# Keeping a recurrence's last step in the accumulator banks, and spreading a modulation product over four column tiles

## The chip, the cores and the metric

The kernel runs on one core of a Trainium2 chip. The metric is the device time of one execution in microseconds (us). The core has five engines with queues of their own: TensorE (PE; its weight loads are listed as PEld), VectorE (DVE), ScalarE (ACT), GpSimd (POOL) and SyncE (SP), which here only issues DMA transfers. PE writes to eight PSUM banks of 512 columns on 128 partitions; DVE and ACT read them. Engines wait for one another through semaphores.

## The reference

Two blocks of layers act on 512 tokens of width 1024. The first block has two layers; both are modulated by a vector: `mod = silu(c) @ ada_w[i] + ada_b[i]` (and the same for a context vector) gives shift, scale and gate. Layer 0 is a recurrent mixer. Per head and direction a 64x64 state S passes over the 768 tokens (256 of context, 512 of the sequence), once forwards and once backwards:

```python
sa = einsum("bhvk,bhk->bhv", S, kk_t)
S = S * w_t - sa * (kk_t * a_t) + v_t * k_t
o = einsum("bhvk,bhk->bhv", S, r_t)
```

Layer 1 is a differential attention; the second block adds two layers of mixed attention. Everything is in float32.

## The kernel before

**Chunks and units.** The recurrence is computed in chunks of 64 tokens (class `Scan`, from L1068). Two heads lie on the 128 partitions, 16 heads are taken in four groups of four, and a unit `u` (24 of them, six per group) is one block of 128 tokens in each direction `d` for four heads (two places `p`, two halves `j`): two chunks `c` per direction. The tokens run forwards for one direction (`FWD`) and backwards for the other (`BWD`); the two directions' outputs are added in `oTs`. A token block is written first by one direction and added to by the other (`first`).

**Three parts per unit.** *prepare* (L1196 to L1244 on PE) transposes the unit's arrays and makes its products in PSUM banks 0 and 1, in seven steps; L1240 is its last. *invert* (L1355 to L1420) inverts a triangular matrix per chunk by levels, in 15 steps, in banks 2 and 3 or 4 and 5 (`x = 2 + 2 * (u % 2)`). L1363 is its first step, L1337 and L1352 are its level products, L1327 transposes, L1390 and L1400 steps 13 and 14. DVE turns step 14 into `QG` (L1495): a matrix G that carries the state over a chunk, and Q that reads it. Step 15 (L1408 to L1418) is sixteen groups of four small matmuls; it writes the state terms to the columns 0 to 255 and the output terms to the columns 256 to 511 of the unit's own banks. Then ACT copies the state terms to `H` (L1455), and the output terms go to `oTs`: copied by ACT where a direction is first (L1462), added by DVE where it is later (L1508; where neither is later, L1512 is an instruction that only signals). *chain* (L1529 on PE, L1555 on DVE) carries the state S through the unit in two halves `h`. In each half PE puts the H terms into banks 6 and 7 by two matmuls with an identity (L1539), adds G times S to them (L1545), and multiplies S by Q in the other columns (L1551); DVE makes the new S with a decay factor, by two instructions, one for each 64 partitions (L1566), and adds the outputs to `oTs` by two more (L1576).

**Shapes.** Step 15's matmuls, those of the levels and of the chain are 64x64 tiles: `half(j)` is partitions 0 to 63 or 64 to 127, and a tile's row half is where its operands lie, its column half where its output lies. Each float32 matmul appears as two records, and each record has a weight load of its own.

**Order of the work.** Every engine runs the same interleaving, written by `together` (L1683) and `pace`: in loop `u` it merges chain(u) (two yields and an end, weighted 3), steps 9 to 15 of invert(u+1), steps 1 to 8 of invert(u+2), and prepare(u+3) (7 steps, 11 with a readout), each spread evenly over the loop. So step 15 of unit u+1 comes at the loop's end, followed by step 8 of unit u+2 (L1352) and the last step of prepare (L1240); the next loop begins with L1363. Engines take instructions strictly in this order. A *readout* (L1597 on) normalises a finished group's outputs; of eight pairs of heads six are read out beside prepare, in loops 6, 8, 12, 14, 18 and 20, the last two in the next stage (`Mid`).

**Waits around the change.** Step 1 of unit u (L1363) reuses the banks of unit u-2 and waits until ACT (`a=12`) and DVE (`v=8`) have taken its step 15. Step 15 waits for `QG` (`v=7`), whose source it overwrites. Each chain half waits for S (`ch_s`) and for DVE's output addition (`ch_o`).

**Loads.** SyncE fetches a unit's arrays two units ahead (L1165 on: it waits for prepare(u-2) and for `QG` of unit u-4), and between them the 512 KB pieces of layer 1's modulation matrix into a ring of two (`wm1`), waiting for the product that frees a piece (L524).

**Modulation of layer 1.** Its rows are made inside the recurrence. In each of the units 0 to 11, at step 6 of prepare, PE multiplies two pieces by `s0` (silu of the two vectors, two columns) with 512 moving columns (L543), two rows in turn, to two column places (partitions 64 and 96 of bank 6). After four units two rows are complete: ACT copies them (L554), and at units 4, 8, 12 PE *turns* them by eight small matmuls (L565), DVE adds the bias (L575), and prepare's first step (L1202) waits for that.

Of the kernel before, what the change touches and what calls it, by code (L numbers as in the profile page):

```python
# [34 lines left out]
for _name, _w in (("ident", 128), ("ones", 128), ("blk", 128), ("eps", 8)):  # L35
    CCOLS[_name] = (_n, _w)
    _n += _w
# [10 lines left out]
def constants():  # L48
# [6 lines left out]
    con[:, 384:392] = np.array([1e-6, 1e-5, 64e-5, 1e-12, 0, 0, 0, 0])[None]  # L55
    rc = np.zeros((128, NRC), f)
# [532 lines left out]

class Mix:  # L590
# [477 lines left out]
class Scan:  # L1068
# [5 lines left out]
    def __init__(self, K, c):  # L1074
# [3 lines left out]
        self.room = K.sb(c, "room", [4608])  # L1078
        self.bkv = K.sb(c, "bkv", [2, 2, 3, 2, 2, 64])
        self.mod = Modulation(K, 1, K.sb(c, "wm1", [2, 8, 128]), K.sb(c, "mrow1", [1, 512]),  # L1080
                              [(2 * (u // 4) + x, u % 4) for u in range(12) for x in range(2)],
                              lambda c: (6, 64 + 32 * (c % 2)), False)
# [11 lines left out]
        self.QG, self.H = K.sb(c, "QG", [2, 2, 2, 256]), K.sb(c, "H", [2, 2, 256])  # L1094
# [14 lines left out]
        for u in range(24):  # L1109
            if self.turn(u) is not None:  # L1110
                self.turn_use[u] = len(self.use)
                self.use.append((s.mod_out, self.mod.out0 + self.turn(u) + 2))
# [10 lines left out]
        self.adds = [sum(not self.first(x, d) for x in range(u) for d in range(2)) for u in range(25)]  # L1123

    @staticmethod
    def turn(u):

        return u // 4 * 2 - 2 if u in (4, 8, 12) else None
# [12 lines left out]
    @staticmethod  # L1141
    def tile(u, d):
        return (FWD, BWD)[d][u % 6]

# [43 lines left out]
    def pe_prepare(self, e, u):  # L1188
# [4 lines left out]
        if c is not None:  # L1193
            self.free(e, self.turn_use[u])
            for x in range(2):
                m = self.mod.pe_turn(e, c + x, ps[:, x, 0:8])  # L1196
            m.then_inc(s.pp_mm, 1)
# [50 lines left out]
    def act_prepare(self, e, u):  # L1248
# [15 lines left out]
        if u in (3, 7, 11):  # L1264
            if u > 3:

                e.wait_ge(s.pp_mm, self.turn_use[u - 3] + 1)
            for x in range(2):
                self.mod.act_row(e, u // 4 * 2 + x)
# [6 lines left out]
    def dve_prepare(self, e, u):  # L1276
        s, ps, w, i = self.K.s, self.K.psum, u % 3, self.pp_use[u]
        twice = lambda m: m.unsqueeze(1).to_broadcast([128, 2, m.shape[-1]])
        if self.turn(u) is not None:
            e.wait_ge(s.pp_mm, self.turn_use[u] + 1)  # L1280
            for x in range(2):
                self.mod.dve_out(e, self.turn(u) + x, ps[:, x, 0:8])
# [28 lines left out]
    def iv_at(self, u, a=None, v=None, mm=None):  # L1311

        M, A, V = self.iv[u % 2]
        if a is not None:
            return A, 12 * (u // 2) + a
        if v is not None:
            return V, 8 * (u // 2) + v
# [37 lines left out]
    def pe_invert(self, e, u):  # L1355
# [48 lines left out]
        e.wait_ge(*self.iv_at(u, v=7))  # L1404
        for d, c in QUADS:
            q = blk64(2 * d + c)
            for p, j in TILES:
                e.matmul(ps[half(j), x + p, q], self.bkl[half(p), w, 1, 2 * d + c, j, :], self.vax[half(p), w, 0, 2 * d + c, j, :], start=True,  # L1408
                         stop=False)
            for p, j in TILES:  # L1410
                W2 = self.W[half(p), c, 128 * (2 * d + j) + 64:128 * (2 * d + j) + 128]
                e.matmul(ps[half(j), x + p, q], self.bkl[half(p), w, 2, 2 * d + c, j, :], W2, start=False, stop=True)
            for p, j in TILES:
                e.matmul(ps[half(j), x + p, blk64(4 + 2 * d + c)], self.vax[half(p), w, 0, 2 * d + c, j, :],
                         self.LK[half(p), w, j, blk64(4 + 2 * d + c)], start=True, stop=False)
            for p, j in TILES:
                W2 = self.W[half(p), c, 128 * (2 * d + j) + 64:128 * (2 * d + j) + 128]
                m = e.matmul(ps[half(j), x + p, blk64(4 + 2 * d + c)], W2, self.bkl[half(p), w, 0, 2 * d + c, j, :], start=False,  # L1418
                             stop=True)
# [3 lines left out]
    def act_invert(self, e, u):  # L1423
# [28 lines left out]
        e.wait_ge(*self.iv_at(u, mm=15))  # L1452
        if u >= 2:
            e.wait_ge(s.ch_mm, 2 * (u - 1))
        m = e.activation(self.H[:, u % 2], banks[:, :, 0:256], ACT.Copy)  # L1455
        for d in range(2):
            if self.first(u, d):
                n = self.tile(u, d)
                if u >= 12 and u % 6 == 0 and d == 0:

                    e.wait_ge(*self.use[self.ro_use[2 * (u // 6 - 2) + 1]])
                m = e.activation(self.group(u)[:, :, 128 * n:128 * n + 128], banks[:, :, 256 + 128 * d:384 + 128 * d],  # L1462
                                 ACT.Copy)
        m.then_inc(a, 1)
        yield

    def dve_invert(self, e, u):
# [31 lines left out]
        e.wait_ge(*self.iv_at(u, a=12))  # L1499
        if u:  # L1500

            e.wait_ge(s.ch_o, 2 * self.chained)
            e.wait_ge(*self.iv_at(u - 1, v=8))
        later = [d for d in range(2) if not self.first(u, d)]
        for d in later:
            n = self.tile(u, d)
            o = self.group(u)[:, :, 128 * n:128 * n + 128]
            m = e.tensor_tensor(o, o, banks[:, :, 256 + 128 * d:384 + 128 * d], ALU.add)  # L1508
        if later:
            m.then_inc(v, 1)  # L1510
        else:
            e.nop().then_inc(v, 1)  # L1512
# [12 lines left out]
    def pe_chain(self, e, u):  # L1525
        s, ps, I = self.K.s, self.K.psum, self.K.ident
        S, Q, G, H = self.S, self.QG[:, u % 2, :, 0], self.QG[:, u % 2, :, 1], self.H[:, u % 2]
        e.wait_ge(*self.iv_at(u, a=12))
        e.wait_ge(*self.iv_at(u, v=7))  # L1529
        for h in range(2):  # L1530
            z = 2 * u + h
            sc = z % 2
            if z:
                e.wait_ge(s.ch_s, z)
                e.wait_ge(s.ch_o, z)
            if u % 6 == 0 and h == 0:
                e.wait_ge(s.s_set, u // 6 + 1)
            for j in range(2):
# [3 lines left out]
            for p, d in QUADS:  # L1542
# [4 lines left out]
            low = 0 if self.tile(u, 0) < self.tile(u, 1) else 1  # L1547
            for p, d in QUADS:
                c = h if d == 0 else 1 - h
                for j in range(2):  # L1550
                    m = e.matmul(ps[half(j), 6 + j, blk64(4 + 2 * (d ^ low) + p)], S[half(j), sc, 2 * p + d, :],  # L1551
                                 Q[half(j), p, blk64(2 * d + c)], start=True, stop=True)
# [3 lines left out]
    def dve_chain(self, e, u):  # L1556
        s, ps, S = self.K.s, self.K.psum, self.S
        o = self.group(u).rearrange("x p (q t) -> x q p t", t=64)
        for h in range(2):
# [3 lines left out]
            for j in range(2):  # L1563
                a, b = 2 * self.tile(u, 0) + h, 12 + 2 * self.tile(u, 1) + 1 - h
                pc = self.K.pcA[half(j), 2 * (u // 6):2 * (u // 6) + 2, a:b + 1:b - a]
                m = e.tensor_tensor(S[half(j), 1 - sc].rearrange("x (p d) v -> x p d v", p=2),  # L1566
                                    ps[half(j), 6 + j, 0:256].rearrange("x (p d v) -> x p d v", p=2, d=2),
# [1620 lines left out]
```

## Time and profile before

| what | value |
|---|---|
| device time, median of 3 runs | 2525.03 us (2523.11 to 2528.29) |
| span of the profiled execution | 2537.7 us |
| PE busy in it | 2172.6 us (86%) |
| DVE, ACT, POOL busy | 1354.0, 1152.3, 681.8 us |
| recurrence | about 507 to 1212 us of the span |

The profile is of one execution on the chip. The span goes from the first to the last instruction of the program; the page shows no time around it, and it is longer than the timed runs by 0.5%. In a timeline row the columns are: start and length in us, engine, line, operation, out<-in, shape, count of records merged, and in brackets how long the engine was idle before it and what ended that. L12 is line 12 of the kernel before.

### The profile page before, as it was taken

The numbers are of one execution on the slowest core, as the hardware profiler recorded it, in microseconds if no ns is written. First come the engines' busy times: TensorE is split into PE (matmuls) and PEld (weight loads), VectorE is DVE, ScalarE is ACT, GpSimd is POOL, SyncE is SP. The second block draws the span as 40 slices with busy tenths as digits, with TensorE's granted clock in tenths as the row PEclk, the third lists the DMA queues.
The fourth block names the chain that finished last, engine by engine and source line by source line (L and its number), as shares of the span: only waits on it lengthen the run. The fifth ranks groups of instructions, "written<-read, shape, count | busy, mean of one in ns | idle before, by whom it ended". The sixth has DMA issues, their size and how long they took to land.

```text
span 2537.7 us, 59405 instructions
## 1 busy us (share of the span) xinstructions
PE 2172.6 (86%) x25764; PEld 1625.2 (64%) x25764; DVE 1354.0 (53%) x2324; ACT 1152.3 (45%) x1933; POOL 681.8 (27%) x412
## 2 busy tenths in 40 slices
PE   8799999288888888887789999996888987898888
PEld 2587777067766767676667666663666665666666
DVE  1357878434444455454345666664356663466752
ACT  2466767233333334343335454543355553355552
POOL 0334443200001011011433222222443332433332
PEclk9899999589998899998989999997999998999998
DMA  7215453652332222312313111111222221222222
GB/s 259 71 59 170 132 159 117 179 147 78 100 105 75 68 63 51 78 43 71 135 56 108 51 50 54 55 42 43 90 75 83 67 67 66 67 79 76 63 67 67
DMA packets 156163, 221.37 MB, mean 87 GB/s; under 512 B 84480, under 2 KB 109312, under 8 KB 155136
## 3 DMA queue, kind: packets, MB, share of 16 engines
q1 hardware_dynamic: 144800, 174.32, 22.4%
q0 software_dynamic: 9952, 40.11, 5.2%
q8 instruction: 204, 3.34, 0.5%
q10 hardware_dynamic: 1152, 3.15, 0.3%
q14 instruction: 55, 0.45, 0.1%
HBM read 164.84 MB, written 42.21 MB: 82 GB/s over the span
## 4 chain that ended last, share of the span: by engine, by line
PE 59%; DVE 15%; ACT 11%; issue 8%; POOL 4%; DMA 2%; SPq 0%; ACTq 0%; DVEq 0%; POOLq 0%
PE ps L257 8%; PE ps L259 7%; PE ps L258 7%; PE ps L1337 3%; PE ps L543 3%; PE ps L1327 2%; PE ps L1352 2%; PE ps L2257 2%; PE ps L396 2%; PE ps L2794 2%; PE ps L2217 1%; PE ps L2771 1%; PE ps L1202 1%; ACT p L2277 1%; DVE s L921 1%
## 5 line engine op out<-in xcount | busy, mean ns | idle before, releaser
L242 POOL TENSOR_TENSOR wbl<-wb,wbh 128x1024 fp32r<-128x1024 f32 x128 | 309.4, 2418 | 661.3 <-ACT wbh L237 657.5
L257 PE MATMUL ps<-hTh,wah 128*128 128x512 f32 (+1 forms) x512 | 180.6, 353 | 17.3 <-POOL wal L242 10.8
L257 PE MATMUL ps<-hT2h,wbh 128*128 128x512 f32 x416 | 180.2, 433 | 10.7 <-POOL wbl L242 10.5
L258 PE MATMUL ps<-hTl,wah 128*128 128x512 f32 (+1 forms) x512 | 174.9, 342 | 0.0
L259 PE MATMUL ps<-hTh,wal 128*128 128x512 f32 (+1 forms) x512 | 174.7, 341 | 0.0
L257 PE MATMUL ps<-hT1h,wbh 128*128 128x512 f32 (+1 forms) x432 | 169.0, 391 | 3.1 <-POOL hT1l L2398 3.1
L344 POOL TENSOR_TENSOR ro<-ro 128x256 f32<-128x256 f32 (+1 forms) x12 | 11.9, 993 | 586.7 <-DVE ro L328 586.7
L237 ACT ACTIVATE wbh<-wb 128x1024 fp32r<-128x1024 f32 x128 | 134.6, 1052 | 69.5 <-PE ps L1936 43.5
L259 PE MATMUL ps<-hT2h,wbl 128*128 128x512 f32 x416 | 164.5, 395 | 0.0
L258 PE MATMUL ps<-hT2l,wbh 128*128 128x512 f32 x416 | 163.9, 394 | 0.0
L242 POOL TENSOR_TENSOR wal<-wa,wah 128x1024 fp32r<-128x1024 f32 x34 | 102.2, 3008 | 219.2 <-ACT wah L237 219.2
L259 PE MATMUL ps<-hT1h,wbl 128*128 128x512 f32 (+1 forms) x432 | 157.1, 364 | 0.0
L258 PE MATMUL ps<-hT1l,wbh 128*128 128x512 f32 (+1 forms) x432 | 156.9, 363 | 0.0
L1439 ACT ACTIVATE DE<-ps 128x512 f32<-128x512 f32 x96 | 57.3, 597 | 212.7 <-PE ps L1337 212.7
L1487 DVE COPY_PREDICATED Y<-rc,ps 128x512 f32<-128x512 int32 x120 | 86.1, 736 | 116.2 <-ACT DE L1439 84.0
L257 PEld LDWEIGHTS ps<-hTh,wah 128*128 128x128 f32 x512 | 99.7, 195 | 41.9 <-issue 17.5
L258 PEld LDWEIGHTS ps<-hTl,wah 128*128 128x128 f32 x512 | 99.8, 195 | 10.9 <-issue 1.4
L259 PEld LDWEIGHTS ps<-hTh,wal 128*128 128x128 f32 x512 | 99.7, 195 | 10.6
L2277 ACT ACTIVATE p<-ps,st,rqa 128x768 f32<-128x768 f32 x64 | 63.5, 992 | 92.0 <-DVE st L2321 91.0
L257 PEld LDWEIGHTS ps<-hT2h,wbh 128*128 128x128 f32 x416 | 78.8, 189 | 39.4 <-POOL wbl L242 14.5
L257 PEld LDWEIGHTS ps<-hT1h,wbh 128*128 128x128 f32 x432 | 82.2, 190 | 28.2 <-issue 10.5
L2860 DVE TENSOR_SCALAR pc<-pc,stc 128x256 f32<-128x256 f32 (+3 forms) x128 | 90.5, 707 | 4.5
(410 smaller groups left out, 5612.6 us busy)
## 6 DMA issues: line engine op xcount, KB each, us to landing
wb<-in_w_in SPq DMA_DIRECT2D x56, 512.0 KB, 3.5
s_str_dram<-s POOLq DMA_DIRECT2D x48, 576.0 KB, 8.7
wm<-in_ada SPq DMA_DIRECT2D x48, 512.0 KB, 4.5
bkv<-s_str_dram SPq DMA_DIRECT2D x96, 192.0 KB, 3.3
wa<-in_rw_in SPq DMA_DIRECT2D x34, 512.0 KB, 4.4
wb<-in_da_in SPq DMA_DIRECT2D x32, 512.0 KB, 3.4
ARI<-s_str_dram SPq DMA_DIRECT2D x96, 128.0 KB, 3.4
wb<-in_w_out SPq DMA_DIRECT2D x16, 512.0 KB, 3.5
```

The costliest lines, as they stand in the source:

```text
L237: e.activation(self.hi[:, n % 2], self.raw[:, n % 3], ACT.Copy).then_inc(self.K.s.w_hi, 1)
L242: e.tensor_tensor(self.lo[:, n % 2], self.raw[:, n % 3], self.hi[:, n % 2].bitcast(F32), ALU.subtract).then_inc(self.K.s.w_lo, 1)
L257: e.matmul(z, wh[:, k, :], hi[:, k, a:b], start=k == 0, stop=False)
L258: e.matmul(z, wh[:, k, :], lo[:, k, a:b], start=False, stop=False)
L259: m = e.matmul(z, wl[:, k, :], hi[:, k, a:b], start=False, stop=k == 7)
L396: m = e.matmul(self.K.psum[:, self.banks[j], 0:b - a], self.K.ones, self.rows[k % self.n][:, a:b], start=k == 0, stop=k == 7)
L543: m = e.matmul(self.row(c)[0], K.s0[:, 2 * kk + d, :], rows[:, d, :], start=kk + d == 0, stop=kk + d == 4)
L1337: m = e.matmul(ps[half(h), x + c, blk64(2 * d + q)], self.L[half(c), w, j, blk64(2 * d + p)], rhs, start=True, stop=True)
L1439: e.activation(self.DE[:, u % 2, 1 - l % 2, :, 256:512], banks[:, :, 256:512], ACT.Copy).then_inc(a, 1)
L1487: e.copy_predicated(self.Y[:, l - 1], twice(self.mY[l - 1]), banks[:, :, 0:256]).then_inc(v, 1)
L2277: e.activation(self.p[cc][z % 3][:, :], psum[:, 4 + 2 * cc:6 + 2 * cc, :].rearrange("p a n -> p (a n)")[:, 0:768], ACT.Exp, scale=self.rq[ ...
L2860: e.tensor_scalar(pp[:, 0:n], pp[:, 0:n], st[:, 3:4], None, ALU.mult).then_inc(s.sm_df, 1)
```

## The change

Two parts. First, step 15 no longer writes to the unit's own banks: it accumulates straight into banks 6 and 7, where the chain then adds G S and Q S without an identity matmul. `H`, ACT's copies and DVE's L1508 go; DVE makes S by one instruction per half, and takes the outputs of both halves by one instruction per unit (a copy where the block is new, an addition else). In place of its wait for QG, step 15 waits for S and the outputs of the unit before. Row tile `j` of the chain now writes bank 6+p instead of 6+j. Second, layer 1's modulation runs only in the odd units 1 to 11, one whole row each, from a ring of four pieces: 32 matmuls of 128 columns on four column tiles into bank 0; ACT copies the row (before prepare's last step, for which PE waits), and at the even units 2 to 12 one matmul with a selecting matrix `sel` turns it.

```diff
+class Tiled(Modulation):
+    def pe_row(self, e, c, out):
+        K = self.K
+        for kk in range(4):
+            i = 4 * c + kk
+            e.wait_ge(self.sem[i % 4], self.in0[i % 4] + 16 * (i // 4 + 1))
+            rows = self.ring[:, i % 4, :, :].rearrange("p (a b) n -> p a (b n)", a=2)
+            for d in range(2):
+                for t in range(4):
+                    m = e.matmul(out[32 * t:32 * t + 2, :], K.s0[:, 2 * kk + d, :], rows[:, d, 128 * t:128 * t + 128],
+                                 start=kk + d == 0, stop=kk + d == 4)
+            m.then_inc(K.s.mod_mm, 1)
+    def act_row(self, e, c, src):
+        e.wait_ge(self.K.s.mod_mm, self.mm0 + 4 * c + 4)
+        e.activation(self.mrow[:, :], src, ACT.Copy).then_inc(self.K.s.mod_row, 1)
+    def pe_turn(self, e, c, out):
+        self.row_out(e, c)
+        return e.matmul(out, self.mrow[:, :], self.K.C("sel"), start=True, stop=True)
...
@@ prepare on PE, step 6 and 7
-        if self.chunks(u):
-            self.mod.pe_chunks(e, self.chunks(u))
+        if u in range(1, 12, 2):
+            self.free(e, i + 5)
+            self.mod.pe_row(e, u // 2, ps[:, 0, 256:384])
         yield
         self.free(e, self.x_use(u))
+        if u in range(1, 12, 2):
+            self.mod.row_out(e, u // 2)
...
@@ invert on PE, step 1 and step 15
-            e.wait_ge(*self.iv_at(u - 2, a=12))
-            e.wait_ge(*self.iv_at(u - 2, v=8))
+            e.wait_ge(*self.iv_at(u - 2, v=7))
...
-        e.wait_ge(*self.iv_at(u, v=7))
+        if u:
+            e.wait_ge(s.ch_s, 2 * u)
+            e.wait_ge(s.ch_o, u)
         for d, c in QUADS:
-            q = blk64(2 * d + c)
+            q, o = blk64(2 * d + c), self.place(u, d, c)
             for p, j in TILES:
-                e.matmul(ps[half(j), x + p, q], self.bkl[half(p), w, 1, 2 * d + c, j, :], self.vax[half(p), w, 0, 2 * d + c, j, :], start=True,
-                         stop=False)
+                e.matmul(ps[half(j), 6 + p, q], self.bkl[half(p), w, 1, 2 * d + c, j, :], self.vax[half(p), w, 0, 2 * d + c, j, :],
+                         start=(d, c) == (0, 0), stop=False, skip_group_check=True)
...
@@ act_invert
-        m = e.activation(self.H[:, u % 2], banks[:, :, 0:256], ACT.Copy)
...
@@ pe_chain
-        e.wait_ge(*self.iv_at(u, a=12))
+        e.wait_ge(*self.iv_at(u, mm=15))
...
                 e.wait_ge(s.ch_s, z)
-                e.wait_ge(s.ch_o, z)
...
-                e.matmul(ps[half(j), 6 + j, 0:256], I[half(j), half(j)],
-                         H[half(j)].rearrange("x p (q t) -> x p q t", t=64)[:, :, self.at_step(h), :], start=True,
-                         stop=False)
...
-                    e.matmul(ps[half(j), 6 + j, blk64(2 * p + d)], G[half(j), p, blk64(2 * d + c)],
-                             S[half(j), sc, 2 * p + d, :], start=False, stop=(p, d) == (1, 1))
+                    e.matmul(ps[half(j), 6 + p, blk64(2 * d + c)], G[half(j), p, blk64(2 * d + c)],
+                                 S[half(j), sc, 2 * p + d, :], start=False, stop=False, skip_group_check=True)
...
@@ dve_chain
+            e.tensor_tensor(S[:, 1 - sc].rearrange("x (p d) v -> x p d v", p=2),
+                            ps[:, 6:8, 0:256].rearrange("x p (q v) -> x p q v", v=64)[:, :, self.at_step(h), :],
+                            pc.unsqueeze(3).to_broadcast([128, 2, 2, 64]), ALU.mult).then_inc(s.ch_s, 1)
+            if h == 1:
+                self.dve_output(e, u)
...
+        if self.first(u, 0):
...
+            e.tensor_copy(o, new).then_inc(s.ch_o, 1)
+        else:
+            e.wait_ge(s.ch_o, u)
+            e.tensor_tensor(o, o, new, ALU.add).then_inc(s.ch_o, 1)
```

The next stage (`Mid`) waits for step 15 and QG of the last two units instead of ACT's and DVE's copies. Buffers keep their places in memory through a filler (`gap`) and a smaller `room`.

## Rows read from the trace of the kernel before

**Rows 1.** The page: span, PE's busy time (share, instructions), the instruction queue (packets, MB).

```profile
span 2537.7 us, 59405 instructions
...
PE 2172.6 (86%) x25764; PEld 1625.2 (64%) x25764; DVE 1354.0 (53%) x2324; ACT 1152.3 (45%) x1933; POOL 681.8 (27%) x412
...
q8 instruction: 204, 3.34, 0.5%
```

**Rows 2.** Stretches: busy us (count) of PE, PEld, DVE, ACT, POOL; clock; DMA share; GB/s.

```profile
507.00:1212.00 705.00, 589.82 (x18337) 478.44 (x18337) 322.06 (x515) 269.36 (x427) 62.48 (x52) 0.93 0.29 82
...
1046.00:1050.00 4.00, 1.36 (x73) 1.16 (x68) 0.75 (x2) 1.18 (x3) 0.00 (x0) 1.00 0.90 216
```

**Rows 3.** Waits, 505 to 1212 us: who waited for whom, us, times, longest.

```profile
PE ps L1240 <- issue: 18.7, 7, 4.5
...
PE ps L1363 <- DVE oT L1508: 14.2, 6, 4.3
...
PE ps L1363 <- DVEq L1512: 10.1, 6, 3.1
```

**Rows 4.** Timeline of PE, from 1043 to 1051 us.

```profile
1046.33 0.64 PE L1240 MATMUL ps<-vax,LK 64*64 64x64 f32 x31
1049.61 0.27 PE L1240 MATMUL ps<-vax,LK 64*64 64x64 f32 x1 [2.64 <-issue]
1049.73 0.66 PE L1363 MATMUL ps<-L,con 64*64 64x256 f32 x8
```

**Rows 5.** Waits of SyncE's queue, 505 to 1212 us.

```profile
SPq L1165 <- DVE QG L1495: 245.3, 12, 26.6
```

**Rows 6.** Timeline of PE, from 1028 to 1034 us: a chain's first half.

```profile
1028.85 0.65 PE L1539 MATMUL ps<-H,con 64*64 64x256 f32 x4
1029.33 0.63 PE L1545 MATMUL ps<-S,QG 64*64 64x64 f32 x16
...
1030.26 0.64 PE L1337 MATMUL ps<-D,L 64*64 64x64 f32 x30
```

**Rows 7.** Groups by line and shape, 505 to 1212 us: count, busy us, mean ns, idle before.

```profile
L1566 DVE TENSOR_TENSOR S<-ps,pcA 64x256 f32<-64x256 f32 x96 | 40.5, 422 | 86.3 <-PE ps L1551 85.6
...
L1539 PE MATMUL ps<-H,con 64*64 64x256 f32 x192 | 30.8, 393 | 2.6 <-DVE oT L1576 1.9 <-ACT H L1455 0.7
...
L1508 DVE TENSOR_TENSOR oT<-oT,ps 128x256 f32<-128x256 f32 x24 | 9.0, 417 | 18.0 <-ACT H L1455 18.0
```

**Rows 8.** Timeline from 760 to 765 us, a loop with a readout.

```profile
760.19 0.69 DVE L350 SCALAR_TENSOR_TENSOR ro<-ro 128x512 f32<-128x512 f32 x1 [1.15 <-POOL ro L346]
...
761.69 1.13 PE L1363 MATMUL ps<-L,con 64*64 64x256 f32 x8 [3.60 <-DVE oT L1508]
...
763.04 0.72 DVE L1476 COPY_PREDICATED E<-rc,ps 128x512 f32<-128x512 int32 x1
```

**Rows 9.** Timeline of PE: layer 0's product (22 us) and layer 1's (717 us).

```profile
22.03 1.88 PE L543 MATMUL ps<-wm,s 128*2 128x512 f32 x4
...
717.27 1.89 PE L543 MATMUL ps<-wm,s 128*2 128x512 f32 x8
...
719.09 0.33 PE L1327 MATMUL ps<-con,DE 128*128 128x128 f32 x1
```

**Rows 10.** Timeline from 699 to 703 us: a turn.

```profile
699.73 1.52 PE L565 MATMUL ps<-con,mrow 2*128 2x2 f32 x16
...
701.59 1.09 PE L1202 MATMUL ps<-con,bkv 128*128 128x128 f32 x8 [0.33 <-DVE modc L575]
```

**Rows 11.** Timeline of PE, from 1200 us, and of ACT behind it.

```profile
1200.92 0.34 PE L1408 MATMUL ps<-vax,bkl 64*64 64x64 f32 x8 [1.35 <-DVE QG L1495]
...
1205.01 0.65 PE L1539 MATMUL ps<-H,con 64*64 64x256 f32 x4 [0.70 <-ACT H L1455]
...
1208.52 0.65 PE L1539 MATMUL ps<-H,con 64*64 64x256 f32 x4 [1.94 <-DVE oT L1576]
...
1219.83 1.75 ACT L1850 ACTIVATE yTh<-yr 128x768 fp32r<-128x768 f32 x2 [3.10 <-DMA yr<-s_y_dram]
```

More of the change, by code:

```diff
@@ L587, in ready, with __init__, row_out @@
         e.wait_ge(self.K.s.mod_out, self.out0 + 8)
+class Tiled(Modulation):
+    def __init__(self, K, layer, ring, mrow):
+        self.K, self.layer, self.ring, self.mrow, self.n = K, layer, ring, mrow, 4
+        self.order = [divmod(i, 4) for i in range(24)]
+        s = K.s
+        self.sem = [s.mod_in0, s.mod_in1, s.mod_in2, s.mod_in3]
+        self.in0 = [K.count(f"mod_in{i}", 16 * 6) for i in range(4)]
+        self.mm0, self.row0, self.out0 = (K.count("mod_" + w, k) for w, k in (("mm", 24), ("row", 6), ("out", 8)))
+    def pe_row(self, e, c, out):
[5 more added lines that the diff above has]
+            for d in range(2):
+                for t in range(4):
+                    m = e.matmul(out[32 * t:32 * t + 2, :], K.s0[:, 2 * kk + d, :], rows[:, d, 128 * t:128 * t + 128],
[4 more added lines that the diff above has]
+        e.activation(self.mrow[:, :], src, ACT.Copy).then_inc(self.K.s.mod_row, 1)
+    def row_out(self, e, c):
+        e.wait_ge(self.K.s.mod_row, self.row0 + c + 1)
+    def pe_turn(self, e, c, out):
+        self.row_out(e, c)
+        return e.matmul(out, self.mrow[:, :], self.K.C("sel"), start=True, stop=True)
 class Mix:
@@ L1122, in __init__ @@
         self.iv = [(s.iv_mm0, s.iv_a0, s.iv_v0), (s.iv_mm1, s.iv_a1, s.iv_v1)]
-        self.adds = [sum(not self.first(x, d) for x in range(u) for d in range(2)) for u in range(25)]
     @staticmethod
     def turn(u):
-        return u // 4 * 2 - 2 if u in (4, 8, 12) else None
+        return u // 2 - 1 if u in range(2, 13, 2) else None
     @staticmethod
@@ L1143, in tile, with place @@
         return (FWD, BWD)[d][u % 6]
+    def place(self, u, d, c):
+        low = 0 if self.tile(u, 0) < self.tile(u, 1) else 1
+        return blk64(4 + 2 * (d ^ low) + c)
     def first(self, u, d):
@@ L1263, in act_prepare @@
         yield
[L1264 to L1269, printed above, removed]
+        if u in range(1, 12, 2):
+            if u > 1:
+                e.wait_ge(s.pp_mm, self.turn_use[u - 1] + 1)
+            self.mod.act_row(e, u // 2, ps[:, 0, 256:384])
         yield
@@ L1280, in dve_prepare @@
             e.wait_ge(s.pp_mm, self.turn_use[u] + 1)
-            for x in range(2):
-                self.mod.dve_out(e, self.turn(u) + x, ps[:, x, 0:8])
+            self.mod.dve_out(e, self.turn(u), ps[:, 0, 0:8])
             if u == 12:
@@ L1497, in dve_invert @@
         yield
-        e.wait_ge(*self.iv_at(u, a=12))
[L1500 to L1512, printed above, removed]
         yield
@@ L1583, in dve_chain, with dve_output @@
             e.memset(S[:, 0], 0.0).then_inc(s.s_set, 1)
+    def dve_output(self, e, u):
+        s = self.K.s
+        lo, hi = sorted(self.tile(u, d) for d in range(2))
+        o = self.group(u).rearrange("x p (n t) -> x p n t", t=128)[:, :, lo:hi + 1:hi - lo, :]
+        new = self.K.psum[:, 6:8, 256:512].rearrange("x p (d t) -> x p d t", d=2)
+        if self.first(u, 0):
+            if u >= 12 and u % 6 == 0:
+                e.wait_ge(*self.use[self.ro_use[2 * (u // 6 - 2) + 1]])
+            e.tensor_copy(o, new).then_inc(s.ch_o, 1)
+        else:
+            e.wait_ge(s.ch_o, u)
+            e.tensor_tensor(o, o, new, ALU.add).then_inc(s.ch_o, 1)
     def none_chain(self, e, u):
```

88 lines of the change are left out of this document (28 added, 60 removed).

## The prediction

> **What bounds the kernel now.** I read the page first: TensorE (PE) is busy 86% of a 2537.7 us span [rows 1]. That span is one profiled execution, 12.7 us above the median of the timed runs (2525.03 us). The terms below are microseconds of that execution and are taken off the median as they are; scaling by 0.995 would change their sum by 0.2. Next the busy time by stretches: the recurrence, the only stage that the change touches, runs from 507 to 1212 us, 705 us, with PE busy for 589.82 of them, DVE for 322 and ACT for 269 [rows 2]. So PE's own order of work sets the pace, and every microsecond that leaves PE's order counts unless a wait takes its place. The remaining 115 us of PE are idle. What ends them stands in the list of waits: twelve stops before L1363 (the first step of the next inversion but one) that ended on DVE's L1508 or on its neighbour, 24.3 us; and stops of 18.7 us in the middle of L1240, put down to "issue", where no engine was awaited [rows 3].
>
> That second kind matters. The timeline of one loop shows it [rows 4]: L1240, close behind the dense last step of the inversion, starts at 1046.33, stops after 31 of 32 records, and goes on at 1049.61 (idle 2.64 us). Across this stop the 16 DMA engines are 90% busy [rows 2]. Instructions come by DMA too, in 204 packets of 3.34 MB [rows 1]; PE alone has 2 x 25764 matmuls and weight loads, so a packet holds about 250 instructions (an estimate: 3.34 MB over 51528 is 65 bytes each). My reading: PE ran through two packets in the dense last step while the next one stood behind the loads of a coming unit, which SyncE issues as soon as DVE's QG is done (SyncE waited on it 12 times, 245 us [rows 5]). The change leaves that trigger alone.
>
> **The change part by part.**
>
> *No H, no identity matmuls.* Each half of a chain loses L1539: four records, 1028.85 to 1029.33, 0.48 us of PE time until L1545 starts [rows 6]; the list counts 192 records, 48 groups [rows 7]. Behind them in PE's order are the chain's own matmuls and then the two inversions, so the time is on the path: what follows the chain (L1337, ACT's copy, DVE's Y, L1352) simply starts earlier. The 46 groups before the last unit at 0.46 (0.48 less some that already overlapped a wait): **-21 us**. The chain's 32 state and output records per half remain, two row tiles at a time, 0.93 us (1029.33 to 1030.26) [rows 6]. What the last step adds to banks 6 and 7 replaces what it wrote to its own banks, as many records of the same form: 0. On DVE, two S operations of 0.42 us per half become one, four output additions and two L1508 per unit become one instruction of 512 columns [rows 7]; on ACT the H copy goes. Neither engine is the bound, so by themselves: 0.
>
> *The waits before L1363* vanish in their present form, since the step now waits for QG only, which PE passed three steps earlier. Upper bound 24.3 us [rows 3]. What is late next? In the loops with a readout, DVE is stuck behind GpSimd: L350 at 760.19, then L1508, and PE goes on at 761.69 after 3.60 us [rows 8]. Without L1508, L1363 would run at once, but DVE's L1476, which needs it, still comes after L350 and two more readout operations, near 763 instead of 763.04 + 0.72. PE has about 3 us of work to do before it needs L1476, so most of the 3.6 is gained there. But a stop on instruction delivery can now come where L1363's wait gave the packet time to arrive, and 2.64 us is its price [rows 4]. In the loops where both occur today, a shorter L1363 wait only lengthens the other. Bounds -24 and -3; taken **-10 us**: half of the stops replaced.
>
> *The last step's new waits* are the chain's S and output of the unit before. In the order of PE they lie a third of a loop behind that chain, a loop is 705/24 = 29 us, and DVE needs 0.42 + at most 0.83 us for them (0.83 is twice an L1508 of 256 columns [rows 7]). All of PE would stand behind this wait, but DVE has some 9 us for it: 0. The old wait for QG at this place goes: in mid-stage it is 0.12 us and is absorbed by the stop that follows; at the end it is real (tail, below).
>
> *Modulation rows.* Today each of 12 units runs eight records of 512 columns on two column tiles, 717.27 to 719.09, 1.82 us; four such records on one tile took 1.88 us in layer 0 [rows 9], so two column tiles already run together at no cost, 0.43 us a pair. A row of the new form is 64 records of 128 columns on four tiles. If four run together, that is 16 steps of 0.43/4 = 0.107 us, 1.71, with the end 1.82 us, and six of these instead of twelve: -10.9. If only two do, 3.5 us each, 0. If none do, 64 x 0.107 = 6.9 us each: +19. I take four together, by the nearest row, which shows two with no loss. Since the rows stood between QG and the dense step, their loss also takes time from instruction delivery: taken **-8 us**.
>
> By the Trainium skill (TensorE: Matmul & The Clock Gate, Measured speedup vs the span model) three column tiles of 512 columns gave 2.38 times, not 3. Scaled to four tiles that is 3.2 times, an estimate, so a row of 6.9/3.2 = 2.2 us and 2 us less gain than above.
>
> *Turns.* Three turns of 16 records become six of two records. A turn is not bound by its records: in the shown one PE starts L565 at 699.73, and L1202 begins at 701.59, 0.33 us after DVE's modc, which stood behind a Y in DVE's order [rows 10]. A loop without a turn goes from L1337 straight to L1202. One matmul instead of sixteen leaves that modc where it is, so about 1.7 us six times instead of 1.9 us three times: +4.5, some of it under a delivery stop: **+3 us**. PE's extra wait for ACT's row copy before L1240 has about 3.8 us of PE work (L1337, the last step, L1352) ahead of it: 0. The new wait of the row for DVE's bkl copy is earlier than before by two steps: 0 to +3, taken 0. The loads keep their order on SyncE behind a looser condition (four buffers): 0.
>
> *The tail.* After the last unit, the waits for QG (1.35), H (0.70) and oT (1.94) and two L1539 lie in line [rows 11]. The chain would end about 6 us sooner, but the next stage waits for the yr load [rows 11], which queues behind a large load that SyncE issues once the last step is done and its results are taken; this moves by QG's 1.35 and the H and oT steps, about 3.7 us, of which 0.9 is L1539 of the unit before, counted above: **-3 us**.
>
> Sum: -21 - 10 - 8 + 3 - 3 = -39; 2525 - 39 = **2486 us**.
>
> **The rivals.**
>
> *Delivery takes it back.* PE's stops in the dense stretch end when a packet lands, not when PE is ready. Then only L1539, far from that stretch, and the tail count, the L1363 and row terms give nothing, and the turns cost 3: 2525 - 21 - 3 + 3 = 2504 us. For it: the loads' trigger stays, and DMA is 90% busy there. Against: several stops before L1363 are longer than a delivery stop. 0.20.
>
> *Two row tiles in one bank: slower.* The chain now sends row tile j to bank 6+p instead of 6+j, so the pairs that run together share a bank, in different partitions. No instruction before does this, so no row prices it. If such a pair ran one after the other, the 0.93 us of a half would double: 48 x 0.93 = +45, and 2525 - 39 + 45 = 2531 us, slower. It decides from 39/48 = 0.8 us per half. The free end is 0, taken, since the partitions are disjoint. 0.08.
>
> The Trainium skill (TensorEngine Tiling (Array Packing), Gotcha 1: PSUM Pressure) says that different row tiles cannot access one bank at the same time, which speaks for this rival; PSUM — Partial Sum Buffer (PSUM bank collisions raise a hardware error) ties collisions to bank and quadrant, which speaks against it. No row here tells them apart.
>
> *Four streams don't overlap*: pairs or worse, rows give 0 to +19: 2494 to 2513, say 2505 us. For: nothing shown beyond two. 0.08.
>
> *All of the L1363 stops go*, -24, and rows -11: 2525 - 21 - 24 - 11 + 3 - 3 = 2469 us; and the stage, at a granted clock of 0.93 [rows 2], would lose fewer slow stretches: after the 3.60 us stop L1363 took 1.13 us, against 0.66 elsewhere [rows 4, 8]. Say 2465. 0.12.
>
> **How the numbers follow.** The forecast, 2472 to 2500, has 0.52. The range runs from the best rival to the worst end of the four-stream one, **2462 to 2512**, leaving out mainly the shared bank. A measurement tells about 0.2% (5 us) from no change. Faster: 0.52 + 0.20 + 0.08 + 0.12 less a little for unseen waits, 0.87; slower 0.08; same 0.05.
>
> **What would show it.** Right: no L1539; L1545 directly behind L1209 or L1337; no L1508 under L1363's waits; L543's successor x384 in about 1.8 us per row, four starts together; issue stops still near 40 us in total, moved within the loop; L1545 and L1551 still at 0.46 us per 16. Wrong: 16 records of the chain at 0.9 us (shared bank), rows of 3.5 us (pairs), issue stops above 55 us (delivery), or the last step standing on S or oT of DVE.

## The result, and the profile after

The changed kernel takes 2505.24 us (median of 4 runs) against 2526.66 us for the kernel before on the same chip: a ratio of 0.9916, 95% interval 0.989 to 0.9941, so 21 us less. Run once more in a later group of runs (a_again, below) the ratio was 0.9897 (0.9873 to 0.992), 26 us. The forecast was 2486 (39 us less), in a range from 2462 to 2512. Direction and range held, but the time lies outside the inner span of 2472 to 2500, and between a third and a half of the gain did not come.

The page of the changed kernel, span and PE's busy time [rows 1]:

```profile
span 2504.5 us, 59235 instructions
...
PE 2127.5 (85%) x25824; PEld 1607.2 (64%) x25824; DVE 1303.3 (52%) x2180; ACT 1133.6 (45%) x1885; POOL 681.5 (27%) x412
```

The recurrence as one stretch, columns as in [rows 2]:

```profile
506.00:1180.00 674.00, 548.18 (x18399) 462.76 (x18400) 267.42 (x371) 250.19 (x379) 61.90 (x52) 0.93 0.31 85
```

The stretch is 31 us shorter in these two profiled executions. Their whole spans differ by 33 us, where the medians differ by 21: the span of before, 2537.7 us, lies above all four of that kernel's timed runs. The row splits the 31 us: PE's busy time fell from 589.8 [rows 2] to 548.2, by **41.6 us**, even a little more than was forecast as the whole gain; but PE's idle time in the stretch rose from 115.2 to **125.8 us**. What ends that idle time, in the list of PE's waits over the stretch (who waited for whom, us, times, longest, as in [rows 3]):

```profile
PE ps L1394 <- issue: 14.0, 9, 5.4
PE ps L1243 <- DVE modc L577: 13.5, 6, 4.7
PE ps L1409 <- DVE E L1508: 11.5, 4, 3.9
...
PE ps L612 <- DVE bkl L1340: 2.1, 2, 1.0
```

The 24.3 us before L1363 (now L1404) are gone. In their place stand 11.5 us one step later, at L1409, on DVE's E, and 13.5 us at L1243, where a turn waits for modc. Taken one by one in the timelines, the long stops did not go at all. Before, six stops of L1363 were over 2 us, all in loops with a readout: 3.6, 3.1, 4.3, 2.4, 4.3 and 3.1, together 20.8 us. After, the same six loops have a stop each, at L1243 for modc (4.7 and 4.0) or at L1409 for E (2.9, 2.7, 2.0 and 3.9): **20.2 us**. Only the six short ones, 3.4 us, are gone. One of the new ones:

```profile
923.12 0.69 PE L1379 MATMUL ps<-DE,L 64*64 64x64 f32 x32
923.75 1.09 PE L1243 MATMUL ps<-con,bkv 128*128 128x128 f32 x8
927.72 0.90 PE L1409 MATMUL ps<-con,E 128*128 128x128 f32 x4 [2.88 <-DVE E L1508]
```

"Issue" is spread over more lines. PE's stops over 0.4 us that the timeline puts down to issue add up, from the stretch's first instruction to its last, to 39.4 us in 25 stops before and **54.1 us in 34** after. This sum is called the issue stops below.

The timeline of PE, a modulation row and a chain's first half:

```profile
737.14 1.93 PE L612 MATMUL ps<-wm,s 128*2 128x128 f32 x64 [1.04 <-DVE bkl L1340]
739.00 0.69 PE L1394 MATMUL ps<-DE,Y 64*64 64x64 f32 x32
...
741.19 0.65 PE L1558 MATMUL ps<-S,QG 64*64 64x64 f32 x16
741.65 0.57 PE L1563 MATMUL ps<-QG,S 64*64 64x64 f32 x13
```

A row of 64 records takes 1.86 us from start to start (737.14 to 739.00), so the four column tiles do run together. The chain's 16 records with two row tiles in one bank still take 0.46 us (741.19 to 741.65).

And the tail, the last step of the last unit and the chain behind it:

```profile
1173.21 0.29 PE L1452 MATMUL ps<-vax,bkl 64*64 64x64 f32 x8
...
1177.02 0.68 PE L1558 MATMUL ps<-S,QG 64*64 64x64 f32 x16 [0.53 <-DVE S L1576]
...
1179.29 2.85 PE L1960 MATMUL ps<-oT,con 128*128 128x256 f32 x8 [1.12 <-DVE oT L1599]
```

From the last step to the next stage it is 6.1 us in place of 11.0 (1200.92 [rows 11] to 1211.93). What follows is as long as before (1325.2 us from L1960 to the span's end, 1325.8 from L1945). The load of yr moved by less than the chain: ACT goes on behind it 16.1 us after the last step's start in place of 18.9.

### The profile page after: what moved, and what is told of

It reads as the page before. It is cut to its first block, busy times and chain, and to the rows that moved or that the text cites. A ratio compares the mean times of both kernels' runs of the same rounds, so it can differ in the third digit from the quotient of the medians.

```text
span 2504.5 us, 59235 instructions
## 1 busy us (share of the span) xinstructions
PE 2127.5 (85%) x25824; PEld 1607.2 (64%) x25824; DVE 1303.3 (52%) x2180; ACT 1133.6 (45%) x1885; POOL 681.5 (27%) x412
## 4 chain that ended last, share of the span: by engine, by line
PE 41%; DVE 10%; ACT 8%; issue 6%; POOL 2%; DMA 1%; DVEq 0%; ACTq 0%; POOLq 0%; SPq 0%
PE ps L259 6%; PE ps L261 6%; PE ps L260 6%; PE ps L2272 2%; PE ps L1379 2%; PE ps L2809 2%; PE ps L2232 1%; PE ps L2786 1%; PE ps L1369 1%; PE ps L1394 1%; ACT p L2292 1%; DVE pc L2875 1%; PE ps L398 1%; ACT wbh L239 1%; POOL wbl L244 1%
## 5 line engine op out<-in xcount | busy, mean ns | idle before, releaser
L259 PE MATMUL ps<-hTh,wah 128*128 128x512 f32 (+1 forms) x512 | 180.6, 353 | 17.2 <-POOL wal L244 10.7
L1484 ACT ACTIVATE DE<-ps 128x512 f32<-128x512 f32 x96 | 57.4, 597 | 166.6 <-PE ps L1379 166.6
L1481 ACT ACTIVATE DE<-ps 128x512 f32<-128x512 f32 x96 | 57.4, 598 | 99.7 <-PE ps L1394 99.6
```

What stands on the lines that cost most here:

```text
L259: e.matmul(z, wh[:, k, :], hi[:, k, a:b], start=k == 0, stop=False)
L1481: e.activation(self.DE[:, u % 2, 1 - l % 2, :, 0:256], banks[:, :, 0:256], ACT.Copy).then_inc(a, 1)
L1484: e.activation(self.DE[:, u % 2, 1 - l % 2, :, 256:512], banks[:, :, 256:512], ACT.Copy).then_inc(a, 1)
```

## The experiments

All ratios are to the kernel before on the same chip, with 95% intervals; that kernel's median was 2534.8, 2534.9 and 2532.5 us in the three groups of runs. Two theories stood against each other. **Delivery** (theory A in the expectations): PE stops at the ends of instruction packets, behind SyncE's loads, and this took the gain back. **DVE's order** (theory D, and B or T where a run names them): the L1363 wait was only renamed, and the turns were mis-sized, both because E and modc stand behind other work on DVE.

### Loads cut: b_light and a_light

```diff
+        r = slice(0, 128 if u < 4 else 8)
-                e.dma_start(self.bkv[:, w, d, :, :, q, :], src[:, q, ...
+                e.dma_start(self.bkv[r, w, d, :, :, q, :], src[r, q, ...
```

(ARI and the modulation's ring likewise; u is the unit that is loaded, and all units work on unit 0's data.)

> The kernel before, with the unit loads of units 4 to 23 cut to 8 of 128 partitions, and the layer-1 modulation loads after the first four cut likewise (all units then work on unit 0's tiles and decays, so the recurrence computes something else; the instructions of all engines are the same). Theory A, delivery: PE's stops put down to issue come from instruction packets that stand behind these loads; 39 us of them in the recurrence fall below 10, and the time falls by 15 to 35 us, to 2490-2510. Theory B, the stops have another reason (PE's queue, a wait that the trace does not show): they stay near 39 us and the time is within 5 us of the kernel before.

> The changed kernel with the same cut of the loads (the recurrence computes something else). Theory A, delivery took back the gain that the forecast expected: the issue stops fall from 54 us to below 10, and the distance to the kernel before with the same cut grows from 21 us to 33-42 us, the forecast's 39; time about 2455-2470. Theory B, the turns' wait for modc (13.5 us) and the wait for E that took the place of the wait for oT (11.5 us) are what is missing: the issue stops may fall, but the distance between the two cut kernels stays at 18-26 us.

Measured: b_light 2507.71 us, ratio 0.989 (0.987 to 0.991); a_light 2479.99 us, 0.9783 (0.976 to 0.9805). The distance between them is 0.0107 of 2535, 27 us with some 8 either way; it was 21 and 26 with full loads. The stretches, b_light first:

```profile
505.00:1182.00 677.00, 575.49 (x18338) 465.30 (x18339) 322.73 (x515) 269.01 (x427) 63.99 (x52) 0.95 0.12 35
```

```profile
506.00:1160.00 654.00, 545.53 (x18397) 461.62 (x18398) 267.46 (x371) 249.82 (x379) 61.70 (x51) 0.93 0.12 35
```

The DMA share fell from about 0.3 to 0.12, and both kernels gained: 28 us before (1 less 0.989), 29 to 34 after (0.9897 or 0.9916 less 0.9783). The loads therefore cost both kernels, and about as much. The distance lies between what the two theories expected, nearer to B, but with its 8 us it reaches into both: that the loads are not the main part of what separates the forecast from the result is likely, not shown. And the issue stops fell only to 23.9 us (before) and 35.3 us (after), not below 10: part of them remains where little else is moved. Such a stop in a_light, with the window around it (DMA share 0.08):

```profile
848.38 0.51 PE L1396 MATMUL ps<-Y,DE 64*64 64x64 f32 x19 [1.70 <-issue]
```

```profile
844.00:849.00 5.00, 3.30 (x210) 3.16 (x214) 1.44 (x2) 0.60 (x1) 0.00 (x0) 1.00 0.08 18
```

Where these stops lie can be counted. Number PE's matmuls, weight loads and semaphore instructions from the start of a trace: all 474 issue stops over 0.4 us in the recurrence, in both kernels and in the twelve other runs' traces, end within two instructions of the same remainder of 256. Packets of 256 instructions, then. The DMA records of the same traces hold the packets too, as transfers of 16 KB on a queue of their own (q8 [rows 1]). At every one of the 474 stops PE went on 1.1 to 1.6 us after the last such transfer had landed. So an issue stop ends when the next packet has come. The transfer itself took 0.9 to 1.5 us in a_light's stops, and in 21 of the 29 it started 0.8 to 1.5 us after PE had begun the packet before. The two together with the 1.1 to 1.6 us behind the landing are the rate: at 22 of the 29 stops a packet began 3.4 to 4.0 us after the one before it, while the mean in its stretch is 654 us for (18397 + 18398)/256 = 144 packets, 4.5 us. PE runs close to the rate at which packets come, and a dense step that could go faster waits. With the full loads more of the transfers start late: at 18 of the 34 stops of the changed kernel over 1.5 us after the packet before had begun, against 8 of 29 in a_light.

### The modulation alone: mod_only

```diff
-        self.mod = Modulation(K, 1, ...
+        self.mod = Tiled(K, 1, K.sb(c, "wm1", [4, 8, 128]), K.sb(c, "mrow1", [128]))
...
+            self.mod.pe_row(e, u // 2, ps[:, 0, 256:384])
```

(The chain and the last step stay as before.)

> The kernel before with the new layer-1 modulation alone (four column tiles, six turns, four load buffers), the recurrence's chain and last step as before. The forecast's terms: rows -8, turns +3: 2520 us. Theory B, the turn's wait behind DVE's order costs some 13 us and eats what the rows save (12 x 1.82 less 6 x 1.9 = 10.4 us): within 5 us of the kernel before, so that the chain's part of the measured -21 is -16 to -26. Theory A (four 0.5 MB loads now go out together with a unit's load): slower than before by 2 to 10 us, with more issue stops than 39 us.

Measured: 2534.08 us, ratio 0.9998 (0.9981 to 1.0014). Its stretch, and two of PE's waits:

```profile
506.00:1209.00 703.00, 577.56 (x18589) 482.18 (x18590) 322.24 (x515) 267.90 (x427) 61.95 (x51) 0.93 0.30 83
```

```profile
PE ps L1400 <- DVE oT L1545: 15.3, 5, 5.6
...
PE ps L1238 <- DVE modc L577: 7.2, 6, 1.3
```

PE's busy time fell by 12.3 us and its idle time rose by 10.3 (115.2 to 125.4): the rows' gain is real, and the six turns (7.2 us) with a little more issue (42.8) take it back, as theory B had it. So, to some 4 us, all of the measured gain is the chain's side of the change, which was not run by itself. Here L1400's stops on oT still absorb what DVE is late; in the full change, where they are gone, the same lateness shows up at E and modc.

### Where the readout stands on DVE: a_dve and b_dve

The timeline of the changed kernel, unit 10's turn behind a readout, DVE and PE:

```profile
756.31 0.39 PE L627 MATMUL ps<-con,mrow 128*128 128x8 f32 x2
758.40 0.96 DVE L1668 TENSOR_TENSOR ro<-ro 128x768 f32<-128x768 f32 x1
759.39 0.68 DVE L1670 TENSOR_SCALAR ro<-ro,par 128x768 f32<-128x768 f32 x1
759.99 0.72 DVE L1508 COPY_PREDICATED E<-rc,ps 128x512 f32<-128x512 int32 x1
760.60 0.72 DVE L1519 COPY_PREDICATED Y<-rc,ps 128x512 f32<-128x512 int32 x1
761.22 0.15 DVE L577 TENSOR_TENSOR modc<-ps,par 128x8 f32<-128x8 f32 x1
...
761.42 1.97 PE L1243 MATMUL ps<-con,bkv 128*128 128x128 f32 x8 [4.72 <-DVE modc L577]
```

The turn's matmul was done at 756.7; DVE came to modc at 761.22, behind the readout's end, E and a Y. The granted clock around it, in windows:

```profile
757.00:761.00 4.00, 0.00 (x0) 0.00 (x0) 3.26 (x5) 0.04 (x1) 1.42 (x2) 0.54 0.70 271
761.00:764.00 3.00, 2.58 (x12) 2.42 (x12) 0.36 (x2) 0.52 (x1) 2.85 (x2) 0.50 0.00 1
```

PE stood still, the clock went to the lower level (0.50, 1.2 GHz), and L1243 then took 1.97 us. The experiment holds the readout's end back on DVE until the next unit's preparation:

```diff
-        for j, (a, b) in enumerate(self.cols):
-            self.rs.dve_last(e, 2 * gp + j, sq[:, a:b], rr[:, a:b])
+        if gp < 5:
+            self.late = gp
...
+        gp, self.late = self.late, None
+        if gp is not None:
+            self.dve_late(e, gp, 0)
```

> The changed kernel with the end of a readout on DVE (two operations that wait for GpSimd, and the two behind them) moved into steps 2 and 6 of the next unit's preparation, so that E, Y and modc no longer stand behind them. Theory D, the wait for oT was only renamed, to E and modc behind the readout: L1409's stops on E fall from 11.5 us to below 3, those of L1243 on modc at units 10 and 12 from 8.7 to about 2.5, and the time falls by 8 to 16 us (ratio 0.985-0.9885). Theory A, delivery: the issue stops take the greater part, ratio 0.9885-0.9925.

> The kernel before, with the end of a readout on DVE moved into the next unit's preparation, as in a_dve. Theory D, the wait of 24.3 us before L1363 and what took its place in the changed kernel (E 11.5 us, modc 8.7 us at units 10 and 12) have one cause, DVE's order around a readout: the six long stops on oT go and the time falls by 8 to 16 us (ratio 0.9935-0.997), less than the 32 us that a_dve gained over the changed kernel, since without a turn behind the readout less stood there; the distance to a_dve is then the forecast's 39 us or so (33-45). Rival, the edit helps every kernel alike: 25 us or more here (ratio below 0.990), and the distance to a_dve stays at 21-25 us.

Measured: a_dve 2483.28 us, ratio **0.9788** (0.9767 to 0.9808); b_dve 2513.64 us, 0.9914 (0.9892 to 0.9937). In a_dve, the same place, the waits and the stretch follow. Five of the six long stops are gone; the 3.9 us on E is that of the last readout, which the edit leaves as it was:

```profile
753.67 0.39 PE L627 MATMUL ps<-con,mrow 128*128 128x8 f32 x2
...
755.32 1.09 PE L1244 MATMUL ps<-con,bkv 128*128 128x128 f32 x8 [1.26 <-DVE modc L577]
```

```profile
PE ps L1244 <- DVE modc L577: 6.8, 6, 1.3
...
PE ps L1415 <- DVE E L1514: 3.9, 1, 3.9
```

```profile
507.00:1154.00 647.00, 540.25 (x18398) 455.72 (x18399) 260.78 (x371) 249.58 (x379) 61.11 (x51) 0.95 0.32 88
```

The stops on E and modc fell from 25.0 to 10.7 us, the issue stops to 48.2, and PE's busy time by 8 us with the same instructions, at a granted clock of 0.95 in place of 0.93 (L1244 takes 1.09 us at full clock). That is 28 to 32 us on the changed kernel (0.9916 or 0.9897 less 0.9788), twice what I expected: PE's busy time and the issue stops were missing in my sum. In the kernel before the same edit gave 22 us. The waits of its L1363 (here L1369), 24.3 us, fell to 10.7, again all but one of the six long ones. Waits and stretch:

```profile
PE ps L1369 <- DVEq L1518: 6.7, 5, 4.8
...
PE ps L1369 <- DVE oT L1514: 4.0, 5, 1.1
```

```profile
507.00:1187.00 680.00, 582.87 (x18339) 470.94 (x18340) 315.95 (x515) 269.33 (x427) 61.02 (x51) 0.94 0.31 85
```

So theory D holds for the cause of the stops (one order on DVE stood behind the L1363 wait, and behind E and modc after it). The sizes lie between it and the rival that the edit helps both kernels alike. With that order out of the way the change is worth 0.9914 less 0.9788, 32 us with some 8 either way. The 21 and 26 us of the change by itself have some 6 either way, so that the order takes from the change, and not only from both kernels, is not clear of noise in the times.

### The turns a step earlier: a_turn

```diff
             self.mod.pe_turn(e, c, ps[:, 0, 0:8]).then_inc(s.pp_mm, 1)
+            yield
```

(with the same pause on the other engines.)

> The changed kernel with each of its six turns one step of the planned order earlier than the transposes of its unit (PE does a step of another unit between the turn's matmul and L1243, so that the round trip to DVE's modc lies beside other work). Theory T, the turns were mis-sized: the stops of L1243 on modc fall from 13.5 us to below 6 and the time by 5 to 10 us (ratio to the kernel before 0.9875-0.9895 in place of 0.9916). Theory A, delivery: PE's issue stops grow by what the turns gain, and the time stays within 4 us of the changed kernel (0.990-0.993).

Measured: 2505.24 us, ratio 0.9876 (0.9852 to 0.99); PE's waits:

```profile
PE ps L1413 <- DVE E L1512: 18.6, 6, 4.4
```

The stops on modc are gone altogether, but E's grew from 11.5 to 18.6 us, six stops for the six readouts: E stands on DVE behind the same readout, and PE now meets it first. Issue stops are 60.2 us, more than in the changed kernel. The ratio lies in theory T's bounds, but its interval holds a_again's 0.9897 and reaches theory A's 0.990, the issue stops grew by 6.1 us, and the profiled stretch is no shorter than the changed kernel's. Alone, this edit is not shown to gain.

### Loads spread: a_spread, a_dve_spread, a_all

```diff
+                if u >= 4:
+                    e.wait_ge(*self.iv_at(u - 2, mm=2 * d + q + (2 if u % 2 == 0 and u <= 12 else 1)))
```

(and the modulation loads behind later steps of the same inversion.) a_dve_spread adds a_dve's edit, a_all also the earlier turns.

> The changed kernel with the unit loads no longer started all at once by QG: two loads each behind steps 1, 2, 3 and 4 of an inversion of the next loop, and the modulation loads behind its steps 1, 2 or 5, 6, one at a time. The same bytes. Theory A, delivery: PE's issue stops fall from 54 us to below 20 us and the time from 2505 to 2465-2485. Theory B: the stops move or stay, the time is within 5 us of the changed kernel (2500-2510).

> a_dve with the loads spread, without the earlier turns. If the turns' round trip still costs something (6.8 us of modc stops in a_dve), the ratio lies 0.002 to 0.004 above a_all's 0.9726, at 0.975-0.977; if it is hidden by delivery anyway, it is equal to a_all within 0.0015.

> The changed kernel with the loads spread as in a_spread, the turns a step earlier and the readout's end on DVE moved into the next unit's preparation. If the three are separate terms: about 14 us (a_spread) plus 7 plus 10, ratio to before 0.9916 less 0.012 = 0.979. If packets limit PE at a rate of its own, whatever the loads do (35 us of issue stops stayed in a_light), the sum is not reached: ratio 0.983-0.987, with issue stops of 50 us or more.

Measured: a_spread 2500.15 us, ratio 0.9861 (0.9838 to 0.9884); a_dve_spread 2476.93 us, 0.9764 (0.9739 to 0.9788); a_all 2469.48 us, **0.9726** (0.9702 to 0.975). By the ratios spreading is worth 9 to 14 us on the changed kernel, with some 8 either way: between the two theories. Its issue stops fell only from 54.1 to 47.6. On top of a_dve it gives 0.0024, and the earlier turns another 0.0038, no longer behind the readout; each of these two is within the intervals. The stretch of a_all (this execution, 2458 us, is 11 us below its median):

```profile
505.00:1132.00 627.00, 527.79 (x18397) 447.36 (x18397) 262.29 (x371) 248.72 (x379) 61.76 (x51) 0.97 0.34 91
```

Its issue stops are 47.5 us in 48, just short of the 50 of a_all's second theory, yet the time is below both expectations: PE's busy time is 20 us lower than in the changed kernel with the same instructions, at a clock of 0.97. This version beats both kernels: by 69 us (0.0274 of 2535) and by 43 to 48 us (0.0171 or 0.019).

### Half a packet further: a_shift, a_shift2, a_again

```diff
         e.wait_ge(self.K.s.tables, 32)
+        for _ in range(64):
+            e.matmul(self.K.psum[:, 0, 0:2], self.K.ident, self.K.ident[:, 0:2], start=True, stop=True)
```

(a_shift2: 32, with 8 columns of weights.)

> The changed kernel with 64 extra matmuls of 2 columns (128 PE instructions with their weight loads) in the 32 us in which PE waits for the first unit's data. If PE's issue stops come from packets of 256 instructions, all of them move by half a packet to other instructions of the same steps, at the same count modulo 256; their sum may change, by chance, by some 10 us either way, and the time by as much. If they come from the work itself (PE's queue behind a dense step), they stay at the instructions where they are and the time stays within 3 us.

> The changed kernel once more, beside the next three on one chip, so that their ratios have a neighbour: 0.989 to 0.994 of the kernel before.

> a_shift added a whole packet (an fp32 matmul is two matmul records and two weight loads), 256 instructions, and so moved nothing against the packets' ends; its extra 27 us lay before the recurrence. Here 32 small matmuls, 128 instructions, half a packet, with 8-column weights. If PE's issue stops come at packets' ends, those in the recurrence all move by half a packet, to other instructions than L1456 near 698, L1463 near 723 and L1394 near 895 us; their sum may change by 10 us either way. If they come from the work itself, they stay where they are.

a_shift took 2531.06 us (0.9984, 0.997 to 0.9998) and did not do what was meant: an fp32 matmul is two matmul records and two weight loads, so it added a whole packet, and it delayed the stage's start (L1243 at 527.92 in place of 506.63):

```profile
500.62 27.43 PE L1738 MATMUL ps<-con 128*128 128x2 f32 x128 [26.99 <-DMA rc<-in_rc]
527.92 1.95 PE L1243 MATMUL ps<-con,bkv 128*128 128x128 f32 x8
```

Its time says nothing of the packets. a_again: 2506.35 us, at 0.9897 where it was expected. a_shift2: 2502.06 us, 0.9874 (0.985 to 0.9898), not clear of a_again's; issue stops 47.9 us against 53.4. The long stop near 698 us, in a_again and then in a_shift2:

```profile
698.27 0.37 PE L1456 MATMUL ps<-W,bkl 64*64 64x64 f32 x2 [3.68 <-issue]
```

```profile
694.25 0.34 PE L1394 MATMUL ps<-Y,DE 64*64 64x64 f32 x9
697.50 0.51 PE L1394 MATMUL ps<-Y,DE 64*64 64x64 f32 x19 [2.91 <-issue]
```

In a_again PE stops inside the last step, before its L1456; in a_shift2 that step runs through and the stop comes some 60 records later, in L1394. All stops moved like this: with 128 more instructions ahead of them they stand at the same count modulo 256 as in a_again. It is the packet's end that stops PE, not the work at that place.

## Why the prediction was right or wrong

- **L1539, -21: right.** The line is gone, the two blocks of the chain follow each other at 0.46 us. With mod_only at 0.9998, the measured 21 to 26 us are the chain's side of the change, to some 4 us.
- **L1363's waits, -10: the step that failed.** The prediction said that without L1508 the step would run at once, that PE had about 3 us of work before it needed the next result, and that "most of the 3.6 is gained there". L1363 did run at once. But what was late was DVE as a whole, behind the end of a readout, and E and modc stand in the same place: the six long stops were 20.8 us before and 20.2 after, so that of 24.3 us only 4 were gained. The issue stops that were to replace half of the old ones rose by 14.7 us (39.4 to 54.1; the prediction had "near 40"), so that the term came to +11. Most of that rise is not the loads' doing, since 11.4 us of it stay when they are cut (23.9 to 35.3). Each issue stop ends with the landing of a packet; that there are more of them because a denser order meets the packets' rate more often is argued. b_dve and a_dve show that the readout's end makes the long stops: held back, it took away five of the six in each kernel, worth 22 us before and 28 to 32 us after.
- **Modulation rows, -8: right by itself.** Twelve rows of 1.82 us became six of 1.86, so -10.7, less 2.1 on bkl, which had been bounded by 3 and taken as 0. The estimate from the Trainium skill (TensorE: Matmul & The Clock Gate, Measured speedup vs the span model) had been 2.2 us a row, for 3.2 times; against the prediction's 6.9 us for one tile, this trace gives 6.9/1.86 = 3.7 times.
- **Turns, +3: about right, where no readout is near.** Four of the six stops on modc are 1.05 to 1.27 us, 4.8 together, where three were 1.0 before; L627 costs 0.39 us a turn where L565 cost 1.52 in the turn shown. That is 3.8 + 6 x 0.39 - 3 x 1.52 = +2. The two others (4.72 and 3.96, at units 10 and 12) are two of the six readout stops above; in mod_only, where L1400 still absorbs those, the stops on modc are 7.2 us. Rows and turns together came to nothing clear of noise in mod_only, where -5 was forecast.
- **The rival "delivery takes it back"** had 2504 us and the measured time is 2505. Part of its mechanism is in the traces: issue stops end when a packet lands, they grew to 54.1 us, just under the 55 that the prediction named as its sign, and the L1363 term gave nothing. But that term failed first because the six waits for DVE stayed, the rows did give what was forecast, and with the loads cut the change gains 27 us with some 8 either way, which does not tell it from 21 or 26. That its time came out to 1 us is luck in part.
- **Two row tiles in one bank: refuted**, 0.46 us per 16 records as before. The Trainium skill (TensorEngine Tiling (Array Packing), Gotcha 1: PSUM Pressure) says that row tiles cannot access one bank at once. For the disjoint partitions here the trace does not agree: 16 records take no longer than into two banks.
- **New waits of the last step, 0, and tail, -3: right.** PE stops nowhere on S or oT inside the stage; the tail is 4.9 us shorter, of which 0.96 are two L1539, so 3.9. (The prediction's "about 6 us" for the chain's end was too much: its rows, 1.35, 0.70, 1.94 and 0.96, add up to 4.95.)
- **Readings of rows that were off, without weight in the sum.** The 0.33 us in [rows 10] is PE's idle time before L1202, not its distance from modc's end. L1508 is there 24 times for 24 units [rows 7], so twice in half of the units and not in each. The range was to run from the best rival to the worst end of the four-stream one, which by their own sums are 2465 and 2513, not 2462 and 2512.

The sum as measured: -21 for L1539, -4 + 14.7 for L1363 and issue, -8.6 for the rows, +2 for the turns, -4 for the tail: -21, where the runs have -21 and -26. The division is by stops in one profiled execution of each kernel, and these two are 33 us apart in their spans, so some 12 us of that stand in no term. Stops also overlap in cause, since one that goes lets PE run into the next packet's end sooner, so the single terms are not exact.

## What to carry to other kernels

When a wait is about to go, look at why the engine that is waited for is late, not at the instruction named: if it is late with everything, the wait moves to its next result, as the six stops did here (20.8 us, then 20.2). Busy time and idle time of the bounding engine, one stretch before and after, show at once whether work was removed in vain. And a stop of PE costs twice where the granted clock falls behind it (0.50 after the 4.72 us stop): the edits that shortened the stops also took 7 to 20 us off PE's busy time with the same instructions.

## What the runs showed of the hardware

PE's instructions come in packets of 256, an fp32 matmul of this kernel being four of them, and PE goes on 1.1 to 1.6 us after the packet's transfer has landed (474 stops). Where it waits for one with the loads cut, the packet began 3.4 to 4.0 us after the one before (22 of 29 stops), with the DMA engines 8% busy in one such window. The Trainium skill (Runtime: NRT & Kernel Launch, Instruction fetch mechanics) has the 256-instruction blocks and calls the cost of crossing one mostly hidden. In this case's trace it was not: the stops at these blocks' ends are 54 us of a 674 us stage. Moving the packets' ends by half a packet changed the issue stops from 53.4 to 47.9 us, with no difference in the time that is clear of noise.
